# Eight load buffers and three split pairs in a streamed-weight decoder step

### What is the reference?

```python
h = rmsnorm(x, norm1_w)
q, k, v, z, xbc, dt, ga, gb = split(h @ w_in)
attn = stick_breaking_attention(rmsnorm(q), [k_past, rmsnorm(k)], [v_past, v])
xs, B, C = split(silu(causal_conv(xbc, conv_state)))
y, ssm_new = ssd_chunked(xs, softplus(dt + dt_bias), -exp(a_log), B, C, ssm_state)
y = rmsnorm((y + d_skip * xs) * silu(z), ssd_norm_w)
x = x + (sigmoid(ga) * (attn @ w_pa) + sigmoid(gb) * (y @ w_pb)) @ w_out
h2 = rmsnorm(x, norm2_w)
return x + (silu(h2 @ w_gate) * (h2 @ w_up)) @ w_down
```

### Which lines change?

The load buffers go from six to eight, the pairs of split weights from four to three, and the lead of the split from three pieces to two. A load buffer takes 4 KB of each partition and a split pair 8 KB, so the memory used stays the same. Everything else follows from these constants.

```diff
-RAW = 6
-RING = 4
-LEAD = 3
+RAW = 8
+RING = 3
+LEAD = 2
```

### What did one profiled run look like?

How to read it: one execution, slowest core, us unless ns; L and a number is a source line. 1 busy time by engine, 2 the same in 40 slices (tenths; PEclk the granted TensorE clock), 3 DMA queues, 4 the chain that set the end, 5 groups by cost and what they waited for, 6 DMA issues and landing times.

```text
span 528.9 us, 7434 instructions; the slowest of 8 cores (524.5 to 528.9 us)
## 1 busy us (share of the span) xinstructions
PE 477.2 (90%) x2728; PEld 349.1 (66%) x2728; DVE 381.6 (72%) x506; ACT 285.6 (54%) x428; POOL 88.4 (17%) x137
## 2 busy tenths in 40 slices
PE   4689989999997979899999999799899899998997
PEld 3468878778886737659778877457455455554554
DVE  0584388877966664549778769756998988887875
ACT  2584564665365474124333343426666787776764
POOL 2100103222233540213332423201000000000000
PEclk9899999999999787969999999879999999999999
DMA  8966532222232521312433333447899999999994
GB/s 219 343 211 196 167 120 81 79 81 81 86 118 82 198 68 53 120 42 98 156 104 121 121 119 121 139 149 237 253 282 335 327 314 317 341 331 319 326 319 139
DMA packets 27004, 96.68 MB, mean 183 GB/s; under 512 B 3416, under 2 KB 3672, under 8 KB 26712
## 3 DMA queue, kind: packets, MB, share of 16 engines
q1 hardware_dynamic: 24648, 89.47, 52.1%
q0 software_dynamic: 1696, 6.12, 3.7%
q10 hardware_dynamic: 624, 0.61, 0.5%
HBM read 93.58 MB, written 2.61 MB: 182 GB/s over the span
## 4 chain that ended last, share of the span: by engine, by line
PE 31%; DMA 15%; DVE 12%; ACT 5%; issue 4%; POOL 1%; DVEq 0%; ACTq 0%; POOLq 0%
DMA w_raw<-weights 15%; DVE w_lo L1338 7%; PE product_bank L654 4%; PE product_bank L655 4%; PE product_bank L657 4%; PE product_bank L646 3%; ACT w_hi L1004 3%; PE spare_bank L896 3%; PE product_bank L647 3%; PE product_bank L648 3%; PE spare_bank L917 2%; PE spare_bank L884 2%; PE spare_bank L908 1%; DVE conv_acc L1498 1%; ACT L983 1%
## 5 line engine op out<-in xcount | busy, mean ns | idle before, releaser
L1338 DVE TENSOR_TENSOR w_lo<-w_raw,w_hi 128x1024 fp32r<-128x1024 f32 x166 | 209.1, 1272 | 71.8 <-ACT w_hi L1004 70.7
L1004 ACT ACTIVATE w_hi<-w_raw 128x1024 fp32r<-128x1024 f32 x166 | 173.9, 1056 | 52.1 <-DMA w_raw<-weights 33.9
L646 PE MATMUL product_bank<-w_hi,split_room 128*72 128x512 f32 (+1 forms) x268 | 113.7, 424 | 9.3 <-DVE w_lo L1338 6.0
L654 PE MATMUL product_bank<-split_room,w_hi 128*128 128x260 f32 x384 | 105.0, 293 | 4.9 <-DVE split_room L1360 4.9
L647 PE MATMUL product_bank<-w_hi,split_room 128*72 128x512 f32 (+1 forms) x268 | 107.5, 401 | 0.0
L648 PE MATMUL product_bank<-w_lo,split_room 128*72 128x512 f32 (+1 forms) x268 | 107.4, 401 | 0.0
L655 PE MATMUL product_bank<-split_room,w_hi 128*128 128x260 f32 x384 | 103.7, 290 | 0.0
L654 PEld LDWEIGHTS product_bank<-split_room,w_hi 128*128 128x128 f32 x384 | 75.5, 197 | 9.1 <-issue 6.1
L657 PE MATMUL product_bank<-split_room,w_lo 128*128 128x260 f32 x384 | 79.2, 288 | 0.0
L655 PEld LDWEIGHTS product_bank<-split_room,w_hi 128*128 128x128 f32 x384 | 75.5, 197 | 1.2 <-issue 0.2
L646 PEld LDWEIGHTS product_bank<-w_hi,split_room 128*72 128x72 f32 (+1 forms) x268 | 38.7, 144 | 44.6 <-DVE w_lo L1338 13.4
(11 more groups left out here) (225 smaller groups left out, 527.1 us busy)
## 6 DMA issues: line engine op xcount, KB each, us to landing
w_raw<-weights SPq DMA_DIRECT2D x166, 512.0 KB, 6.4
x_in<-x_t SPq DMA_DIRECT2D x4, 520.0 KB, 10.2
state_s<-state_t POOLq DMA_DIRECT2D x4, 256.0 KB, 4.0
ssm_prompt<-state POOLq DMA_DIRECT2D x4, 256.0 KB, 2.7
ssm_sample<-state_s POOLq DMA_DIRECT2D x4, 256.0 KB, 2.8
const<-consts ACTq DMA_DIRECT2D x1, 344.0 KB, 5.8
x_in<-x_own POOLq DMA_DIRECT2D x1, 288.0 KB, 5.6
x_in<-norm_w POOLq DMA_DIRECT2D x1, 288.0 KB, 6.4
```

The costliest lines, as they stand in the source:

```text
L646: pe.matmul(out, x[0], w[0], start=start, stop=False)
L654: pe.matmul(out, w[0], x_hl[:, k, 0, cols], start=start, stop=False)
L1004: act.activation(w_hi[:, p % RING], w_raw[:, p % RAW], ACT.Copy).then_inc(sem("hi_made"), 1)
L1338: dve.tensor_tensor(w_lo[:, p % RING], w_raw[:, p % RAW], f32(w_hi[:, p % RING]), ALU.subtract).then_inc(sem("lo_made"), 1)
```

### What were the times without the change?

| | before |
|---|---|
| median of 3 runs | 532.6 us |
| profiled execution, time | 530.68 us |
| its span on the slowest core | 528.9 us |
| PE busy | 477.2 us (90%) |
| DVE busy | 381.6 us (72%) |
| ACT busy | 285.6 us (54%) |
| lower halves (DVE, 166) | 209.1 us |
| upper halves (ACT, 166) | 173.9 us |
| w_raw loads in the chain that ended last | 15% |

### Faster or slower?

The kernel now needs 0.58% more time.

| | before | after |
|---|---|---|
| median | 532.6 us | 535.57 us |
| ratio to before, 95% interval | | 1.0058 [1.0035, 1.0082] |
| span of the profiled execution, slowest core | 528.9 us | 533.3 us |
| PE busy | 477.2 us | 479.7 us |
| DVE busy | 381.6 us | 383.5 us |

The account below looks back on a forecast made before the run. The prediction took TensorE to bound the kernel first, and weight loads from about 388 to 520 us. Its sum was 532.6 - 1.6 (head start) + 2 (late lower halves) = about 533 us, range 528 to 539.

Parts of the forecast that it names:

- the last stretch is bound by the loads, so that only a head start counts there: From about 388 to 520 us the weight loads set the pace, 1.55 us a piece, DMA engines 1.00 busy at 326 GB/s.
- what ScalarE waits for does not move: In ACT's splits: a piece's split still waits for the piece three places earlier, p-1 in both versions; no change.
- the lower half stands behind the taps, and that the loss is 1 to 3 us: On VectorE after a convolved piece: the 1.22 us lower half follows taps of 0.55 + 2.37 us; partly hidden, costing 1 to 3 us.
- one load more ahead is worth 1.6 us: At the beginning of the last stretch: a step releases load p+10, not p+9, a head start of about 1.6 us.
- eight loads in flight do not raise the rate: In the last stretch: the DMA engines are already full, so a deeper load queue brings no higher rate.

### Why the prediction held its range, and where its reasons missed

The forecast was 533 us, unchanged within 2%; the kernel takes 535.57 us, 0.58% more. The range of 528 to 539 us held, and it was wide enough to hold a term that was left out. The sum set a gain of 1.6 us from one load more ahead against a loss of 2 us among the full pieces and just behind them. (Full pieces are multiplied with 520 tokens, own pieces with 72; the full ones are over at about 325 us.) In bytes loaded, the two traces give an estimate of each term at 330 GB/s: a gain of 0.52 MB or 1.6 us by 190 us, a loss of 0.75 MB or 2.3 us from there to 390 us, and a further loss of 0.99 MB or 3.0 us from 390 to 450 us. The first two came about in the size that was forecast (a part of the second may be the lower granted clock, 0.923 against 0.931 from 200 to 390 us); the third was put at nothing.

**The main cause is the shorter lead.** ScalarE makes the upper and VectorE the lower half of each piece of weights before TensorE uses it, and the lead is how many pieces ahead they do so. With the lead of two alone, and load buffers and pairs as before, the kernel took 1.0099 times the time of before [1.0073, 1.0125], some 5.3 us more. The two extra load buffers gave most of that back: without them, lead and pairs of the change cost 1.0146, with them 1.0058. Taken as steps that add to 0.58%, the lead costs 0.99%, the fourth pair given up 0.47%, and the load buffers return 0.88%; the middle one is not shown to differ from nothing, as its two ratios have overlapping intervals. Of the 0.99%, about 0.3% is an estimate of what one load less ahead costs with six buffers, which leaves some 0.7% to late splits. The lead's price with eight buffers was not measured by itself.

**That the last stretch is bound by the loads, so that only a head start counts there: this step failed.** With six load buffers and four pairs and the lead cut from three to two only after the full pieces, the kernel took 1.0069 times the time of before [1.0038, 1.0099], of which an estimated 0.3% is the one load less ahead; with it cut only among the full pieces, 1.0027 [1.0002, 1.0052]. The last stretch was bound by the loads as long as the splits were three pieces ahead. It has steps in which VectorE must await other engines, such as the additions and normalisation around 420 us; the chain of the kernel before already runs through them, and not through loads, from 416 to 430 us. With a lead of two, the lower half of the next piece stands behind such a step while TensorE has only two pieces of 1.4 us left: at 428.06 us TensorE had stood 1.16 us for one. The lower half also frees the load buffer, so a late one stops the loads as well: at 430 to 440 us they fell from 314 to 273 GB/s. With a lead of three there and two among the full pieces they ran at 313 GB/s. How much of this falls to a single step was not tried.

**That what ScalarE waits for does not move: wrong.** The prediction took the split of a piece to wait for TensorE's use of the piece three places earlier in both versions. Counted by steps of the plan the wait does not move; counted by pieces, it was for the piece four places earlier, and is now for the one three places earlier. After 390 us, ScalarE's waits of upper halves for products are 9.3 us per core, against 0.3 before. They are not the main cause: with the lead of two alone, four pairs and six load buffers kept, they were 1.4 us, and TensorE's waits for lower halves after 390 us (11.2 us, against 2.7 before) and the slower loads (286 GB/s from 430 to 440 us) were there all the same.

**That the lower half stands behind the taps, and that the loss is 1 to 3 us: right in its place, and about right in size among the full pieces.** The prediction had the lower half wait behind the convolution's taps on VectorE. TensorE stood 4.4 us ahead of the full pieces x4, x5 and x6, three of the five places where two own pieces follow a full one. Cutting the lead only among the full pieces cost the 0.27%, about 1.5 us. But the taps alone do not make that loss. With the three lower halves moved ahead of the taps, the waits vanished and the kernel took 1.0045 times the time of before [1.0018, 1.0073], within the uncertainty of the 1.0058 of the change. The full piece x6 still started at 178.5 us, against 178.4 with the change and 176.8 before, and x7 at 199.7, 200.0 and 197.0: TensorE then waited 2.86 us for dt_rows, another result of VectorE. From about 143 to 180 us VectorE and ScalarE set the pace: on core 5 VectorE's instructions keep the same spacing before and after the change, 1.24 us apart (the taps behind x5 start at 173.22 and 171.98 us), while TensorE falls behind. The shorter lead enters that stretch with one split piece less in stock; on this reading, reordering only chooses who waits.

**That one load more ahead is worth 1.6 us: the head start is real.** By 190 us the kernel had moved 0.52 MB more than before, which is one piece, and by 320 us still 0.35 MB more, although TensorE was already late. The two buffers themselves gave about 4.7 us, not the 3.1 to 3.2 us of two pieces; the interval of that difference, about ±0.4%, leaves room for both.

**That eight loads in flight do not raise the rate: this held.** From 450 to 500 us core 5 moved 331 GB/s with six and with eight load buffers, the DMA engines 1.00 busy in both; one load took about 10 us and not 7, and 7.3 us with six buffers and the lead of two.

The Trainium skill's page "DMA: Bandwidth & Descriptors" says in the section "Where 436 GB/s comes from" that transfers between HBM and SBUF are bound on the HBM side, at about 358 GB/s for a core. The trace agrees as far as the mean of the eight cores goes: from 450 us on its highest 10 us window in any of these kernels was 345 GB/s. Single cores went past that figure in single windows, up to 379 GB/s (from 520 us on, when the mean of the eight cores was down to 176 GB/s), and there the measurement decides.

### What carries over to other kernels?

A buffer between two stages is worth what it holds in time, and its place decides which wait it covers. Two more raw pieces covered the loads, but the split piece that was given up had covered VectorE's and ScalarE's waits for other work, also in a stretch that looked bound by the loads alone. Before a lead is shortened, look in every stretch, also in those bound by DMA, for steps of the preparing engine that wait on the consuming one, and compare their length with the work left in stock. When a wait is removed by reordering one engine's queue, look at what was pushed back: here the wait returned under another name.

### What was not expected of the hardware?

Nothing of the chip itself; what surprised was how the stages interact. From 390 to 520 us, TensorE on core 5 of before waited only 2.5 us for lower halves, and the loads still had little slack: with the change, one piece of lead less, the DMA share from 430 to 440 us went from 0.94 to 0.88 there, and the rate from 303 to 265 GB/s.
